# A two-layer decoder trunk on one core: the modulation products in six batches of four groups

## The chip, the core and the metric

The kernel runs on one NeuronCore of a Trainium2 chip. The metric is the device time of one execution in microseconds (us), taken as the median of several runs. TensorE is called PE here, VectorE DVE, ScalarE ACT, GpSimd POOL and SyncE SP. SP issues nearly all transfers.

## The reference, cut to what matters

```python
cond = jax.nn.silu(c)                                   # (1, 1024)
for l in range(2):
    mod = cond @ w_ada[l] + b_ada[l]                    # (1, 1024) @ (1024, 6144)
    sh_a, sc_a, gt_a, sh_f, sc_f, gt_f = jnp.split(mod[:, None, :], 6, axis=-1)
    h = rms_norm(x, g_attn[l]) * (1.0 + sc_a) + sh_a
    x = x + (1.0 + gt_a) * token_mixer(h, ...)          # 4 differential + 8 latent heads
    h = rms_norm(x, g_ffn[l]) * (1.0 + sc_f) + sh_f
    y = swiglu(h, ...) if l == 0 else moe_ffn(h, ...)   # dense, then 8 experts, top 2
    x = x + (1.0 + gt_f) * y
return rms_norm(x, g_final)
```

x is 256 tokens by 1024, c one row of 1024; all is f32. The change concerns `mod` alone: per layer one row times a matrix of 1024 x 6144, 25 MB of weights.

## The kernel before

**Weights.** All weights come as units of up to 128 x 2048 f32 (1 MB) through a ring of 11 slots (`raw`, RAW). `static_units()` lists the units in the order in which PE uses them; SP loads unit n as soon as unit n-11 is done (`unit_done`). A unit of an ordinary weight is split: ACT writes its rounded high part `w_hi` (L417, ring of 3), DVE the rest `w_lo` (L423), and PE makes three products for each pair of operands (`products`, L1239 to L1241). A unit of `w_ada` is not split; PE multiplies it as f32 (L1255).

**Modulation.** Each layer has 12 groups of 512 columns of `w_ada`: groups 0, 1 are sh_a, 2, 3 sc_a, 4, 5 gt_a, 6, 7 sh_f, 8, 9 sc_f, 10, 11 gt_f. A group is two units of four K chunks (of eight). `ada_unit` (L1247) issues four matmuls of a unit, one K chunk in each of the four 32-column tiles of the array, so that bank 7 (`ADA`) holds four partial sums in partitions 0, 32, 64 and 96. When both units are done, ACT copies the bank to `ada_p` (`ada_partials`, L560), and PE adds the partial sums with a second product (`ada_combine`): for a gate group (4, 5, 10, 11) one matmul with `selrow` that spreads the row over all partitions (L1264), else four matmuls that turn the row into columns (L1267). DVE adds the bias into `mod` or the gate (`ada_take`, L878, L876) and frees the bank with `ada_used`. The next group's first unit waits for that, so unit, copy, combine and take of the groups follow one another. After groups 3 and 9 DVE makes the scales `mod_a` (L883), for which the next normalisation waits.

**Where the groups stand.** Each engine's program is written out by hand in order. Layer 0: groups 0 to 3 at the front, before anything else on PE; groups 4 to 11 in the attention of layer 0, a unit at each of steps 0 to 15, the combine at steps 2, 4, ... 16. Layer 1: groups 0 to 9 in the dense stage, at the end of blocks j = 0 to 9; groups 10 and 11 in the attention of layer 1, units at steps 0 to 3, combines at steps 2 and 4.

**Attention** has 16 steps (two heads, one tile of 128 queries each) in a pipeline: at step s PE makes the scores of s (L1324), the combine if there is one, the transposes of the probabilities of s-2 (L1337), the values of s-3 (L1353) and the modulation units; DVE scales, adds the bias and takes the maximum (L970, L972), then, in layer 0, works a step of the relative-position bias (`bias_more`, L852, L855), takes reciprocals, the modulation and the output of s-3; ACT makes the exponentials (L621) and copies transposed probabilities (L607). At steps 11 to 13 ACT also splits weights of the output projection, DVE one step later.

**Bias table.** DVE builds it in 41 steps: two at the start of the front and 3, 3, 2 and 1 after each of the four takes (BIAS_AT, 11 in all), one after each of ten input units, as many as are left up to 31 before the rotary products, and one per attention step after that.

**Dense stage** (11 blocks j): unit A(j), the transposes of block j-1 (L1449), unit B(j), the down product C(j-1), and the modulation group, all on PE. ACT applies silu after B(j), and ACT and DVE split the units three ahead.

Of the kernel before, what the change touches and what calls it, by code (L numbers as in the profile page):

```python
# [29 lines left out]
P = 128  # L30
# [33 lines left out]
BIAS_AT = (2, 3, 3, 2, 1)  # L64
# [11 lines left out]

def static_units():
    units = []

    def ada(l, g):  # L80
        units.extend((("ada", l, g, kh), UNIT, False) for kh in range(2))

    for l in range(DEPTH):
        if l == 0:
            for g in range(4):
                ada(0, g)
# [4 lines left out]
        for g in (range(4, 12) if l == 0 else range(10, 12)):  # L91
            ada(l, g)
        units.extend((("wo", l, nh, kh), UNIT, True) for nh in range(2) for kh in range(2))
        if l == 0:
            for j in range(BLOCKS):
                units.append((("A", j), UNIT, True))
                units.append((("B", j), UNIT, True))
                if j:
                    units.append((("C", j - 1), UNIT, True))
                if j < 10:  # L100
                    ada(1, j)
            units.append((("C", BLOCKS - 1), UNIT, True))
    return units
# [25 lines left out]
def build(nc, x_in, pos_in, pos_cols, consts_in, cols_in, b_ada, rel_bias, diff_lambda, g_final, w_static, w_moe, out):  # L129
# [20 lines left out]
    with ExitStack() as ctx:  # L150
# [206 lines left out]
        ada_groups = [(0, g) for g in range(12)] + [(1, g) for g in range(12)]  # L357
# [78 lines left out]
        H_WO = [split_of[("wo", l, 0, 0)] for l in range(DEPTH)]  # L436

# [87 lines left out]
        def _(act):  # L525
# [75 lines left out]
            def attention(l):  # L601
# [7 lines left out]
                first = 4 if l == 0 else 22  # L609
                n_ada = 8 if l == 0 else 2  # L610
                for s in range(NS + 2):
                    S = NS * l + s
                    if s >= 2 and s % 2 == 0 and s // 2 <= n_ada:
                        ada_partials(first + s // 2 - 1)
# [15 lines left out]
            def layer_attention(l):  # L630
                h0 = split_of[("in", l, 0, 0)]
                if l == 0:
                    act.wait_ge(x_loaded, 16)
                    x_squares(("h", 0))
                    for G in range(4):
                        ada_partials(G)
# [66 lines left out]
            for j in range(BLOCKS):  # L703
                if j:
                    aT_hi_part(j - 1, 2, 0)
                act_hi(act, split_unit(h0 + ffn_index[("A", j)] + 3))
# [4 lines left out]
                if j < 10:  # L711
                    ada_partials(12 + j)
# [67 lines left out]
        def _(dve):  # L780
# [87 lines left out]
            def ada_take(G):  # L868

                l, g = ada_groups[G]  # L870
                dve.wait_ge(ada_comb, G + 1)
                if g in (4, 5, 10, 11):
                    gate, row = (gate_a, gate_a_row) if g < 6 else (gate_f, gate_f_row)
                    dve.wait_ge(row, 16 * (l + 1))
                    half = gate[:, (g % 2) * NB:(g % 2 + 1) * NB]
                    nc.vector.scalar_tensor_tensor(half, ADA, 1.0, half, ALU.add, ALU.add).then_inc(ada_used, 1)  # L876
                else:
                    nc.vector.tensor_tensor(mod[:, l, 4 * g:4 * g + 4], ADA[:, 0:4], b_col[:, l, 4 * g:4 * g + 4], ALU.add).then_inc(ada_used, 1)  # L878
                if g in (3, 9):
                    k = 2 * l + (g == 9)  # L880
                    dve.wait_ge(ada_used, G + 1)
                    base, gain = (8, g_attn) if g == 3 else (32, g_ffn)
# [39 lines left out]
            def attention(l):  # L922
# [25 lines left out]
                first = 4 if l == 0 else 22  # L948
                n_ada = 8 if l == 0 else 2
                for s in range(NS + 3):  # L950
# [31 lines left out]
                    if s >= 2 and s % 2 == 0 and s // 2 <= n_ada:  # L982
                        ada_take(first + s // 2 - 1)
# [5 lines left out]
            def layer_attention(l):  # L989
# [4 lines left out]
                if l == 0:  # L994
                    bias_more(BIAS_AT[0])
                    for G in range(4):
                        ada_take(G)
                        bias_more(BIAS_AT[1 + G])
# [97 lines left out]
            for j in range(BLOCKS):  # L1096
                if j:
                    aT_lo_part(j - 1, 2, 0)
                dve_lo(dve, split_unit(h0 + ffn_index[("A", j)] + 3))
# [4 lines left out]
                if j < 10:  # L1104
                    ada_take(12 + j)
# [129 lines left out]
        def _(pe):  # L1235
# [11 lines left out]
            def ada_unit(G, kh):  # L1247

                l, g = ada_groups[G]
                u = Unit(("ada", l, g, kh))  # L1250
# [8 lines left out]
            def ada_combine(G):  # L1259

                l, g = ada_groups[G]
                pe.wait_ge(ada_part, G + 1)
                if g in (4, 5, 10, 11):
                    ins = nc.tensor.matmul(ADA, const("selrow"), ada_p[:, G % 2, :], start=True, stop=True)  # L1264
# [44 lines left out]
            def attention(l):  # L1309
# [47 lines left out]
                first = 4 if l == 0 else 22  # L1357
                n_ada = 8 if l == 0 else 2
# [3 lines left out]
                for s in range(NS + 3):  # L1362
                    if s < NS:
                        score(s)
                    if s >= 2 and s % 2 == 0 and s // 2 <= n_ada:
                        ada_combine(first + s // 2 - 1)
# [4 lines left out]
                    if s < 2 * n_ada:  # L1371
                        G = first + s // 2
                        ada_unit(G, s % 2)
# [94 lines left out]
            for G in range(4):  # L1468
                for kh in range(2):
                    ada_unit(G, kh)  # L1470
                ada_combine(G)
# [4 lines left out]
            pe.wait_ge(evacuated, fill_of[("f", 0, 3)] + 1)  # L1476
            for j in range(BLOCKS):
# [7 lines left out]
                if j < 10:  # L1485
                    for kh in range(2):
# [109 lines left out]
def _pack(inputs, np):  # L1596
# [4 lines left out]
    for name, _, _ in static_units():  # L1601
        kind = name[0]
        if kind == "ada":
            _, l, g, kh = name
            w = _chunks(f["w_ada"][l][kh * 512:(kh + 1) * 512, g * NB:(g + 1) * NB], NB)
# [57 lines left out]
```

## Time and profile before

| | before |
|---|---|
| median of 3 runs | 1517.13 us (1516.22 to 1519.15) |
| profiled execution | span 1516.8 us; no other time is given for it |
| mean granted clock of PE | 0.955 |
| PE busy | 91% of the span |
| DVE, ACT busy | 74%, 59% |
| DMA | 401 MB, mean 264 GB/s |

The profile is of one execution on the chip. "Busy" is time in which an engine had an instruction in work; matmuls overlap, so PE counts as busy while it is not at its peak. A row of the timeline gives start, duration, engine, line, what is written and read, how many instructions are merged, and in brackets how long the engine had been idle and what released it. PE counts two records for each f32 matmul. The granted clock is the share of PE's full clock (2.4 GHz) that was granted; the other level is half of it.

### The profile page before, as it was taken

The page shows a single profiled execution, that of the slowest core. Times are in us where ns is not written, and L with a number is a line of the kernel's source. Part 1 is how long each engine was busy: PE and PEld are TensorE (multiplying, and loading weights), DVE is VectorE, ACT ScalarE, POOL GpSimd, SP SyncE. Part 2 cuts the span into 40 slices and gives each one's busy share as a digit, 9 for nine tenths or more (in the row PEclk, how much of TensorE's full clock was granted, in tenths as well). Part 3 has the DMA queues.
Part 4 walks back from the last instruction along what each step waited for, and adds up shares of the span by engine and source line. Part 5 has one row for each costly group of instructions (what it writes and reads, how often), then busy time and mean ns, then how long its engine had stood idle before and what let it go on. Part 6 is the DMA issues. An engine that isn't in the chain of part 4 may idle for free.

```text
span 1516.8 us, 20536 instructions
## 1 busy us (share of the span) xinstructions
PE 1378.9 (91%) x6684; PEld 1085.2 (72%) x6684; DVE 1123.9 (74%) x1570; ACT 898.5 (59%) x1373; POOL 18.3 (1%) x29
## 2 busy tenths in 40 slices
PE   3887887999999798769999999999999999999995
PEld 1766556777776776657778878878778788777884
DVE  6896655344443534667989899899898998998987
ACT  2443444343333545655777777777777777777774
POOL 0010000000000000000000000000000000000000
PEclk9998878999999899888999999999999999999998
DMA  9744633666665444035989899899888998898980
GB/s 360 296 168 144 245 139 111 250 237 248 263 238 182 143 166 181 1 111 205 355 331 349 337 354 344 340 345 359 329 345 338 356 348 337 340 362 331 349 315 28
DMA packets 57053, 401.16 MB, mean 264 GB/s; under 512 B 6448, under 2 KB 6832, under 8 KB 9776
## 3 DMA queue, kind: packets, MB, share of 16 engines
q1 hardware_dynamic: 56720, 399.52, 70.1%
q10 hardware_dynamic: 288, 1.05, 0.2%
q8 instruction: 27, 0.44, 0.1%
q14 instruction: 18, 0.15, 0.0%
HBM read 399.49 MB, written 1.05 MB: 264 GB/s over the span
## 4 chain that ended last, share of the span: by engine, by line
PE 73%; DVE 5%; issue 3%; ACT 2%; DVEq 0%; POOL 0%; ACTq 0%; POOLq 0%
PE bank L1239 22%; PE bank L1240 21%; PE bank L1241 21%; PE bank L1527 2%; PE bank L1449 1%; PE bank L1255 1%; DVE w_lo L423 1%; PE bank L1275 1%; ACT w_hi L417 1%; PE bank L1267 1%; PE bank L1324 1%; PE bank L1539 1%; PE bank L1540 1%; ACT ada_p L560 0%; PE bank L1353 0%
## 5 line engine op out<-in xcount | busy, mean ns | idle before, releaser
L423 DVE TENSOR_TENSOR w_lo<-raw,w_hi 128x1024 fp32r<-128x1024 f32 (+2 forms) x666 | 769.2, 1206 | 116.8 <-ACT w_hi L417 116.8
L417 ACT ACTIVATE w_hi<-raw 128x1024 fp32r<-128x1024 f32 (+2 forms) x666 | 652.8, 1041 | 78.1 <-PE bank L1241 77.1
L1239 PE MATMUL bank<-w_hi,xg_hi 128*128 128x512 f32 x704 | 287.1, 408 | 3.8 <-DVE xg_lo L1180 3.8
L1240 PE MATMUL bank<-w_lo,xg_hi 128*128 128x512 f32 x704 | 279.3, 397 | 0.0
L1241 PE MATMUL bank<-w_hi,xg_lo 128*128 128x512 f32 x704 | 279.3, 397 | 0.0
L1239 PE MATMUL bank<-w_hi,TH 128*128 128x512 f32 (+2 forms) x440 | 172.9, 393 | 6.7 <-DVE w_lo L423 4.7
L1240 PE MATMUL bank<-w_lo,TH 128*128 128x512 f32 (+2 forms) x440 | 169.2, 384 | 0.0
L1241 PE MATMUL bank<-w_hi,TL 128*128 128x512 f32 (+2 forms) x440 | 168.9, 384 | 0.0
L1241 PEld LDWEIGHTS bank<-w_hi,xg_lo 128*128 128x128 f32 x704 | 132.9, 189 | 32.0
L1239 PEld LDWEIGHTS bank<-w_hi,xg_hi 128*128 128x128 f32 x704 | 133.0, 189 | 31.8 <-issue 3.9
L1240 PEld LDWEIGHTS bank<-w_lo,xg_hi 128*128 128x128 f32 x704 | 133.3, 189 | 28.1
L1239 PE MATMUL bank<-w_hi,expert_aT 128*128 128x512 f32 x352 | 140.6, 400 | 3.5 <-DVE expert_aT L1092 3.5
L1241 PE MATMUL bank<-w_hi,expert_aT 128*128 128x512 f32 x352 | 139.0, 395 | 0.0
L1240 PE MATMUL bank<-w_lo,expert_aT 128*128 128x512 f32 x352 | 139.0, 395 | 0.0
L698 ACT ACTIVATE expert_aT<-bank 128x256 fp32r<-128x256 f32 x88 | 33.9, 385 | 131.6 <-PE bank L1449 131.6
L1239 PEld LDWEIGHTS bank<-w_hi,TH 128*128 128x128 f32 x440 | 85.7, 195 | 21.6 <-DVE w_lo L423 5.1
L1241 PEld LDWEIGHTS bank<-w_hi,TL 128*128 128x128 f32 x440 | 85.2, 194 | 14.5
L1240 PEld LDWEIGHTS bank<-w_lo,TH 128*128 128x128 f32 x440 | 85.6, 194 | 13.9 <-issue 0.5
L692 ACT ACTIVATE silu<-bank 128x256 f32<-128x256 f32 x110 | 41.3, 386 | 88.6 <-PE bank L1241 88.6
L1255 PE MATMUL bank<-raw,cond_rep 128*32 128x512 f32 x384 | 60.3, 731 | 25.9 <-DMA raw<-in_w_static 16.7
L1239 PEld LDWEIGHTS bank<-w_hi,expert_aT 128*128 128x128 f32 x352 | 66.1, 188 | 22.2 <-issue 6.9
L1241 PEld LDWEIGHTS bank<-w_hi,expert_aT 128*128 128x128 f32 x352 | 66.1, 188 | 16.2
(232 smaller groups left out, 1323.2 us busy)
## 6 DMA issues: line engine op xcount, KB each, us to landing
raw<-in_w_moe SPq DMA_DIRECT2D x266, 1024.0 KB, 4.8
raw<-in_w_static SPq DMA_DIRECT2D x103, 1024.0 KB, 4.9
raw<-in_w_static SPq DMA_DIRECT2D x8, 576.0 KB, 3.9
raw<-in_w_static SPq DMA_DIRECT2D x4, 768.0 KB, 17.2
x<-in_x SPq DMA_DIRECT2D x1, 1024.0 KB, 8.3
out<-xn SPq DMA_DIRECT2D x2, 512.0 KB, 2.7
gate_a<-in_b_ada ACTq DMA_DIRECT2D x1, 512.0 KB, 8.7
gate_f<-in_b_ada ACTq DMA_DIRECT2D x1, 512.0 KB, 12.0
```

Of the source, the lines that this page charges most:

```text
L417: nc.scalar.activation(w_hi[:, u.hi_slot, hs], raw[:, u.slot, cs], ACT.Copy).then_inc(hi_ready, 1)
L423: nc.vector.tensor_tensor(w_lo[:, u.slot, cs], raw[:, u.slot, cs], w_hi[:, u.hi_slot, hs].bitcast(F32), ALU.subtract).then_inc(lo_ready, 1)
L692: nc.scalar.activation(silu[:, t, :], b[:, 0:FB], ACT.Silu).then_inc(silu_done, 1)
L698: nc.scalar.activation(aT[tiles][0][:, j % 2, 0:w], b[:, 0:w], ACT.Copy).then_inc(aT_hi_ready, 1)
L1239: nc.tensor.matmul(dst, hi, wh, start=first, stop=False)
L1240: nc.tensor.matmul(dst, hi, wl, start=False, stop=False)
L1241: return nc.tensor.matmul(dst, lo, wh, start=False, stop=last)
L1255: ins = nc.tensor.matmul(ADA[32 * k:32 * k + 32, :], cond_rep[:, 4 * kh + k, :], raw[:, u.slot, k * NB:(k + 1) * NB], start=(kh == 0), sto ...
L1267: ins = nc.tensor.matmul(ADA[:, c:c + 1], ada_p[:, G % 2, c * P:(c + 1) * P], const("selrow")[:, 0:1], start=True, stop=True)
L1275: ins = nc.tensor.transpose(bank[4 + f % 3][0:rows, i * P:(i + 1) * P], src, ident)
L1324: ins = nc.tensor.matmul(dst, q_[:, hh * SEQ + t * P:hh * SEQ + (t + 1) * P], k_[:, hh * SEQ:hh * SEQ + n], start=True, stop=True)
L1527: ins = nc.tensor.matmul(dst, part[:, t, c * P:(c + 1) * P], slot_of[:, t, :], start=(n == 0), stop=(n == 5))
```

## The change

The unit order and the work of a unit change. A layer's 12 groups become three batches of four (b = 0, 1, 2). A batch is eight units, one for each K chunk k; a unit now holds that chunk for all four groups of the batch, and each group has one column tile of the array, which accumulates over the eight units in bank 7. After the eighth unit ACT copies the bank once. The copy then holds the four groups' complete rows in partitions 0, 32, 64 and 96. One combine "cols" turns all four rows into columns (four matmuls with every 32nd column of the identity), and for a gate group a further combine spreads its row with 32 rows of `selrow`. So a layer has three copies, three "cols" combines and, as before, four gate combines; it had 12 copies and eight column combines.

Units and combines also stand elsewhere. Front: eight units, then copy and "cols" of batch (0, 0); ten bias steps before the take, none after it. Attention 0: units at steps 0 to 5 and 10 to 15 (2, 2, 1, 1, 1, 1 each time), copies at steps 6 and 17, combines at steps 7, 8, 9 and 18. Dense stage, whose places are numbered 2j (after the transposes of block j) and 2j+1 (after the down product): the two gate combines of batch (0, 2) at places 1 and 3; units of batches (1, 0) and (1, 1) at places 5 to 9 and 13 to 17 (2, 2, 2, 1, 1); copies in blocks 5 and 9; combines at places 11, 19, 21 and after the last down product. Attention 1: the eight units of batch (1, 2) at steps 0 to 7, copy at step 8, combines at steps 9, 10 and 11. Layer 1 thus has 16 of its units in the dense stage, where it had 20, and eight in attention, where it had four.

```diff
-BIAS_AT = (2, 3, 3, 2, 1)
+BIAS_FRONT = 10
...
+ADA_UNITS = 8
+ADA_ATTENTION = {0: (2, 2, 1, 1, 1, 1, 0, 0, 0, 0, 2, 2, 1, 1, 1, 1), 1: (1,) * 8}
+ADA_DENSE = {5: 2, 6: 2, 7: 2, 8: 1, 9: 1, 13: 2, 14: 2, 15: 2, 16: 1, 17: 1}
...
+        DENSE_STAGES = {1: (0, 2, 2), 3: (0, 2, 3), 11: (1, 0, "cols"), 19: (1, 1, "cols"), 21: (1, 1, 0)}
+        DENSE_TAKES = {1: (0, 2, 2), 2: (0, 2, 3), 6: (1, 0, "cols"), 10: (1, 1, "cols")}
...
-            def ada_partials(G):
-
-                act.wait_ge(unit_done, Unit(("ada", *ada_groups[G], 1)).done)
-                wait(act, ada_comb, G - 1)
-                nc.scalar.activation(ada_p[:, G % 2, :], ADA, ACT.Copy).then_inc(ada_part, 1)
+            def ada_partials(l, b):
+
+                i = ada_batches.index((l, b))
+                act.wait_ge(unit_done, Unit(("ada", l, b, ADA_UNITS - 1)).done)
+                if i >= 2:
+                    act.wait_ge(ada_comb, ada_last[ada_batches[i - 2]])
+                nc.scalar.activation(ada_p[:, i % 2, :], ADA, ACT.Copy).then_inc(ada_part, 1)
...
-                first = 4 if l == 0 else 22
-                n_ada = 8 if l == 0 else 2
+                copies = {6: (0, 1), 17: (0, 2)} if l == 0 else {8: (1, 2)}
...
+                if stage == "cols":
+                    nc.vector.tensor_tensor(mod[:, l, 16 * b:16 * b + 16].rearrange("p (g c) -> p c g", c=4),
+                                            ADA[:, 0:16].rearrange("p (c g) -> p c g", c=4),
+                                            b_col[:, l, 16 * b:16 * b + 16].rearrange("p (g c) -> p c g", c=4), ALU.add).then_inc(ada_used, 1)
...
+                takes = ({7: (0, 1, "cols"), 8: (0, 1, 0), 9: (0, 1, 1), 18: (0, 2, "cols")} if l == 0 else
+                         {9: (1, 2, "cols"), 10: (1, 2, 2), 11: (1, 2, 3)})
...
-                    bias_more(BIAS_AT[0])
-                    for G in range(4):
-                        ada_take(G)
-                        bias_more(BIAS_AT[1 + G])
+                    bias_more(BIAS_FRONT)
+                    ada_take(0, 0, "cols")
...
             aT_lo_part(BLOCKS - 1, 2, 0)
+            ada_take(1, 1, 0)
             dve.wait_ge(unit_done, Unit(("C", BLOCKS - 1)).done)
             gated_add(gate_f, [(b, b // 2, slice((b % 2) * NB, (b % 2 + 1) * NB)) for b in range(4)], FFN_ADDED)
+            ada_take(1, 1, 1)
...
-                if kh == 0:
-                    wait(pe, ada_used, G)
-                for k in range(4):
-                    ins = nc.tensor.matmul(ADA[32 * k:32 * k + 32, :], cond_rep[:, 4 * kh + k, :], raw[:, u.slot, k * NB:(k + 1) * NB],
-                                           start=(kh == 0), stop=(kh == 1), tile_position=(0, 32 * k))
+                if k == 0 and (l, b) != (0, 0):
+                    pe.wait_ge(ada_used, ada_last[ada_batches[ada_batches.index((l, b)) - 1]])
+                for g in range(4):
+                    ins = nc.tensor.matmul(ADA[32 * g:32 * g + 32, :], cond_rep[:, k, :], raw[:, u.slot, g * NB:(g + 1) * NB],
+                                           start=(k == 0), stop=(k == ADA_UNITS - 1), tile_position=(0, 32 * g))
...
+                if stage == "cols":
+                    pe.wait_ge(ada_part, i + 1)
+                    for c in range(4):
+                        ins = nc.tensor.matmul(ADA[:, 4 * c:4 * c + 4], part[:, c * P:(c + 1) * P], ident[:, ::32], start=True, stop=True)
                 else:
-                    for c in range(4):
-                        ins = nc.tensor.matmul(ADA[:, c:c + 1], ada_p[:, G % 2, c * P:(c + 1) * P], const("selrow")[:, 0:1], start=True, stop=True)
+                    pe.wait_ge(ada_used, ada_stage[(l, b, stage)] - 1)
+                    rows = slice(32 * stage, 32 * stage + 32)
+                    ins = nc.tensor.matmul(ADA, const("selrow")[rows, :], part[rows, :], start=True, stop=True)
                 ins.then_inc(ada_comb, 1)
...
             for j in range(BLOCKS):
                 up_half(j, 0, 2, Unit(("A", j)), chunk, 0)
                 if j:
                     transpose_act(j - 1, 2, 0, 0)
+                dense_point(2 * j)
                 up_half(j, 1, 2, Unit(("B", j)), chunk, 0)
...
-                if j < 10:
-                    for kh in range(2):
-                        ada_unit(12 + j, kh)
-                    ada_combine(12 + j)
+                dense_point(2 * j + 1)
             down(BLOCKS - 1, 2, Unit(("C", BLOCKS - 1)), 0)
+            ada_combine(1, 1, 1)
```

## Rows read from the trace of the kernel before

**Rows 1.** The page's chain that ended last: shares of the span by engine.

```profile
PE 73%; DVE 5%; issue 3%; ACT 2%; DVEq 0%; POOL 0%; ACTq 0%; POOLq 0%
```

**Rows 2.** Busy time by stage: attention 0, dense stage. Columns: stage, length, busy (instructions) per engine.

```profile
core 0: us, PE busy (x) PEld busy (x) DVE busy (x) ACT busy (x) POOL busy (x), PEclk, DMA share, GB/s
138.93:216.77 77.84, 67.71 (x376) 40.22 (x376) 47.72 (x116) 35.82 (x111) 0.01 (x1) 0.82 0.61 216
259.79:492.52 232.73, 222.45 (x1064) 167.72 (x1064) 94.97 (x112) 83.83 (x109) 0.00 (x0) 0.98 0.62 231
```

**Rows 3.** Timeline of the dense stage: one modulation group and the next weight matmul.

```profile
316.25 1.92 PE L1255 MATMUL bank<-raw,cond_rep 128*32 128x512 f32 x16
...
318.89 1.05 PE L1267 MATMUL bank<-consts,ada_p 128*128 128x1 f32 x8 [0.72 <-ACT ada_p L560]
...
319.81 0.48 PE L1239 MATMUL bank<-w_hi,TH 128*128 128x512 f32 x1
```

**Rows 4.** Timeline of the dense stage: the first group and the matmuls after it.

```profile
272.65 1.92 PE L1255 MATMUL bank<-raw,cond_rep 128*32 128x512 f32 x16
...
276.76 0.48 PE L1239 MATMUL bank<-w_hi,TH 128*128 128x512 f32 x1
...
277.34 0.63 PE L1241 MATMUL bank<-w_hi,TL 128*128 128x512 f32 x1
...
280.72 0.39 PE L1240 MATMUL bank<-w_lo,TH 128*128 128x512 f32 x1
280.95 0.39 PE L1241 MATMUL bank<-w_hi,TL 128*128 128x512 f32 x1
```

**Rows 5.** Timeline of the dense stage: a gate combine; the last block's first matmul.

```profile
360.37 1.12 PE L1264 MATMUL bank<-ada_p,consts 128*128 128x512 f32 x2 [0.72 <-ACT ada_p L560]
...
485.06 0.50 PE L1239 MATMUL bank<-w_hi,dense_aT 128*128 128x512 f32 x1 [2.52 <-DVE dense_aT L1092]
```

**Rows 6.** Timeline of DVE at the front: first bias step, last take, first split.

```profile
20.86 0.25 DVE L852 TENSOR_SCALAR far<-dist 128x384 bf16<-128x384 bf16 x1
...
46.85 0.16 DVE L878 TENSOR_TENSOR mod<-bank,cols 128x4 f32<-128x4 f32 x1 [1.57 <-PE bank L1267]
...
49.54 0.42 DVE L899 CAST TH<-h 128x512 fp32r<-128x512 f32 x1
```

**Rows 7.** Timeline of DVE: the wait amid the rotary products of layer 0.

```profile
129.01 0.50 DVE L1028 COPY kfull<-mkv 128x256 f32<-128x256 f32 x2 [0.32 <-ACT vm L593]
```

**Rows 8.** Timeline of attention 0: PE at steps 2, 3; DVE at steps 5 to 10.

```profile
142.17 1.13 PE L1324 MATMUL bank<-dT 64*128 64x256 f32 x4
...
147.56 1.93 PE L1255 MATMUL bank<-raw,cond_rep 128*32 128x512 f32 x8 [2.10 <-DVE gate_a L876]
...
160.55 0.69 DVE L970 SCALAR_TENSOR_TENSOR probs<-bank,consts 128x512 f32<-128x512 f32 x1 [1.53 <-PE bank L1324]
...
166.14 0.61 DVE L945 SCALAR_TENSOR_TENSOR o<-bank,rec_lam,o 128x128 f32<-128x128 f32 x2
...
178.83 0.42 DVE L970 SCALAR_TENSOR_TENSOR probs<-bank,bias 128x256 f32<-128x256 f32 x1
```

**Rows 9.** Timeline of attention 1: PE at the scores of steps 2, 5, 8.

```profile
589.10 1.13 PE L1324 MATMUL bank<-dT 64*128 64x256 f32 x4
...
599.62 1.03 PE L1324 MATMUL bank<-mT 96*128 96x256 f32 x4
...
605.07 0.66 PE L1324 MATMUL bank<-mT 96*128 96x128 f32 x4
```

**Rows 10.** Busy time by stretch: front, three of attention 0, expert stage (columns: rows 2).

```profile
14.00:50.00 36.00, 25.45 (x112) 12.80 (x112) 30.92 (x81) 7.54 (x15) 0.90 (x2) 1.00 1.02 420
...
147.50:153.00 5.50, 5.44 (x22) 2.75 (x26) 1.43 (x3) 0.41 (x2) 0.00 (x0) 0.50 0.47 153
154.00:181.00 27.00, 22.87 (x162) 14.80 (x159) 19.52 (x55) 12.00 (x43) 0.00 (x0) 0.99 0.73 259
182.00:201.00 19.00, 19.00 (x76) 11.36 (x79) 7.49 (x17) 8.31 (x21) 0.00 (x0) 0.50 0.46 160
...
700.00:725.00 25.00, 25.00 (x112) 20.15 (x111) 21.74 (x24) 17.58 (x24) 0.00 (x0) 1.00 0.90 333
```

More of the change, by code:

```diff
@@ L90, in static_units @@
         units.append((("ukv", l), UNIT, True))
-        for g in (range(4, 12) if l == 0 else range(10, 12)):
-            ada(l, g)
+        for items in ada_in_attention(l).values():
+            ada(items)
         units.extend((("wo", l, nh, kh), UNIT, True) for nh in range(2) for kh in range(2))
@@ L355, in build @@
         rms = {e: i for i, e in enumerate([("h", 0), ("lat", 0), ("sub", 0), ("f", 0), ("h", 1), ("lat", 1), ("sub", 1), ("f", 1), ("final", 1)])}
-        ada_groups = [(0, g) for g in range(12)] + [(1, g) for g in range(12)]
+        ada_batches = [(l, b) for l in range(DEPTH) for b in range(3)]
+        ada_gates = {0: (), 1: (0, 1), 2: (2, 3)}
+        ada_stages = [(*batch, stage) for batch in ada_batches for stage in ("cols", *ada_gates[batch[1]])]
+        ada_stage = {name: i + 1 for i, name in enumerate(ada_stages)}
+        ada_last = {batch: max(n for (l, b, _), n in ada_stage.items() if (l, b) == batch) for batch in ada_batches}
         steps = []
@@ L705, in _ @@
                     aT_hi_part(j - 1, 2, 0)
+                if j in (5, 9):
+                    ada_partials(1, (j - 5) // 4)
                 act_hi(act, split_unit(h0 + ffn_index[("A", j)] + 3))
@@ L866, in bias_more, with ada_take @@
                     next(bias_work)
[L868 to L873, printed above, removed]
+            def ada_take(l, b, stage):
+                n = ada_stage[(l, b, stage)]
+                dve.wait_ge(ada_comb, n)
+                if stage == "cols":
+                    nc.vector.tensor_tensor(mod[:, l, 16 * b:16 * b + 16].rearrange("p (g c) -> p c g", c=4),
+                                            ADA[:, 0:16].rearrange("p (c g) -> p c g", c=4),
+                                            b_col[:, l, 16 * b:16 * b + 16].rearrange("p (g c) -> p c g", c=4), ALU.add).then_inc(ada_used, 1)
+                else:
+                    gate, row = (gate_a, gate_a_row) if b == 1 else (gate_f, gate_f_row)
                     dve.wait_ge(row, 16 * (l + 1))
-                    half = gate[:, (g % 2) * NB:(g % 2 + 1) * NB]
+                    half = gate[:, (stage % 2) * NB:(stage % 2 + 1) * NB]
                     nc.vector.scalar_tensor_tensor(half, ADA, 1.0, half, ALU.add, ALU.add).then_inc(ada_used, 1)
[L877 to L882, printed above, removed]
+                if stage == "cols" and b != 1:
+                    k = 2 * l + (b == 2)
+                    dve.wait_ge(ada_used, n)
+                    base, gain = (8, g_attn) if b == 0 else (32, g_ffn)
                     nc.vector.scalar_tensor_tensor(mod_a[:, k, :], mod[:, l, base:base + 8], 1.0, gain[:, l, :], ALU.add, ALU.mult).then_inc(mod_ready, 1)
@@ L981, in attention @@
                         nc.vector.reciprocal(rec[:, s - 1, :], psum_p[:, s - 1, :]).then_inc(recip, 1)
-                    if s >= 2 and s % 2 == 0 and s // 2 <= n_ada:
-                        ada_take(first + s // 2 - 1)
+                    if s in takes:
+                        ada_take(*takes[s])
                     if s >= 3:
@@ L1355, in values @@
                     ins.then_inc(pv_done, 1)
-                first = 4 if l == 0 else 22
-                n_ada = 8 if l == 0 else 2
+                in_step = ada_in_attention(l)
+                combines = ({7: (0, 1, "cols"), 8: (0, 1, 0), 9: (0, 1, 1), 18: (0, 2, "cols")} if l == 0 else
+                            {9: (1, 2, "cols"), 10: (1, 2, 2), 11: (1, 2, 3)})
                 pe.wait_ge(acc_act, acc_free[acc_of[("v", l)]][1])
@@ L1364, in attention @@
                         score(s)
-                    if s >= 2 and s % 2 == 0 and s // 2 <= n_ada:
-                        ada_combine(first + s // 2 - 1)
+                    if s in combines:
+                        ada_combine(*combines[s])
                     if 2 <= s < NS + 2:
@@ L1370, in attention @@
                         values(s - 3)
-                    if s < 2 * n_ada:
-                        G = first + s // 2
-                        ada_unit(G, s % 2)
+                    for item in in_step.get(s, []):
+                        ada_unit(*item)
             def layer_attention(l):
@@ L1467, in _ @@
             pe.wait_ge(cond_ready, 1)
-            for G in range(4):
-                for kh in range(2):
-                    ada_unit(G, kh)
-                ada_combine(G)
+            for k in range(ADA_UNITS):
+                ada_unit(0, 0, k)
+            ada_combine(0, 0, "cols")
             layer_attention(0)
@@ L1476, in _, with dense_point @@
             pe.wait_ge(evacuated, fill_of[("f", 0, 3)] + 1)
+            in_dense = ada_in_dense()
+            def dense_point(point):
+                for item in in_dense.get(point, []):
+                    ada_unit(*item)
+                if point in DENSE_STAGES:
+                    ada_combine(*DENSE_STAGES[point])
             for j in range(BLOCKS):
```

57 lines of the change are left out of this document (30 added, 27 removed).

## The prediction

> **What bounds the kernel now.** I read the chain that ended last, then busy time by stage, then the timeline around each batch of modulation products. TensorE (PE) is 73% of the chain [rows 1]. The chain is listed only from 249.6 us on; what stands before it I follow in the timeline. Two stages matter. In the dense feed-forward stage of layer 0 PE is busy 222 of 233 us, while VectorE (DVE) and ScalarE (ACT) are below half [rows 2]: whatever leaves PE's stream there shortens the stage. In attention of layer 0 no engine is full (PE 68, DVE 48, ACT 36 of 78 us), and the granted clock is 0.82: PE, DVE and ACT hand each step to one another. Attention of layer 1 is the same loop without bias steps.
>
> What one modulation group costs in the dense stage stands in [rows 3]: two units in 1.92 us, then PE waits 0.72 us until ACT has copied the bank, then the combine, and the next weight matmul starts 3.56 us after the first unit did. Nothing covers the copy. There are ten such groups.
>
> **Dense stage.** Removed: nine stretches of 3.56 us and the first, 272.65 to 276.76, of 4.11 [rows 3, 4]: 36.2 us. Put back: 16 units at 0.96 (1.92 / 2, [rows 3]): 15.4. A unit keeps its four matmuls and their form; that eight of them accumulate in a bank and not two is not shown, but nothing in a unit's price could grow with it. Two "cols" combines, four matmuls each as now: 2 x 1.05 = 2.1 [rows 3]. Four gate combines: two, after blocks 0 and 1, lie on the path. The rows have only the 128-row form, at 1.12 us [rows 5]; the new one has 32 rows. It lies between 0.96, the price of a unit, which streams as many columns, and 1.12; I take 1.12, its own operation: 2.2. The third falls into the 2.52 us in which PE waits for the last block's activations [rows 5]; the fourth follows the last matmul, while PE waits for the residual adds. Both cost nothing; without that cover 2.2. Sum: 36.2 - 19.7 = 16.5 us.
>
> After the first group eight matmuls take 3.38 us, 0.42 apart, where the next follows at 0.23 [rows 4]: the lower of the two clock levels, 1.2 GHz, after four microseconds of waiting and narrow work. No such stretch is left, so 8 x 0.2 = 1.6 us go as well: 18 us. The copies (ACT, blocks 5 and 9) and takes (DVE) come a block behind their products, and both engines stay below half: neither is late next. The term's range is 15 to 19.
>
> **The queue of weights (SP).** Units are loaded in PE's order, each when the unit eleven before is done, so SP never waits on something that PE reaches later; POOL has no part. What changes is density. From the first product after C(1) to the eighth, PE consumes 14 units of 1.05 MB; a block is (360.37 - 318.89) / 2 = 20.7 us from combine to combine [rows 3, 5], without its group 17.1, a weight unit a third of that, so 6 x 5.7 + 8 x 0.96 = 42 us: 350 GB/s, against 231 on average now [rows 2]. The queues gave 420 GB/s at the start and 333 in the expert stage [rows 10], and eleven units stand ready. I take zero.
>
> **Front.** Four rounds of units, copy, combine and take become one. But DVE builds ten bias steps first. Between the take at 46.85 and the first split at 49.54 lie 0.3 us of the take's own work and one such step, 2.4 us; so the take comes at 20.86 + 10 x 2.4 = 44.9 and not at 46.85 [rows 6]. PE, with units landing each 2.5 us at 420 GB/s [rows 10], is done by about 40. And that bias step no longer stands ahead of the first split. So the stage behind it starts up to 3 us earlier. The step comes back before the rotary products, where DVE waits only 0.32 us now [rows 7], so most of its 2.4 us is paid there. Left: 0.5 us (0 to 3).
>
> **Attention 0.** Removed from the loop: eight copies, eight combines and eight takes, each of which makes PE wait for ACT behind the exponentials and for DVE behind a bias step. Added: one unit more at steps 0 and 1 each; copies at steps 6 and 17; combines at 7, 8, 9 and 18. Step 2's scores start 2 x 0.96 us later than 142.17 and end at 145.2, where DVE takes them up. From there DVE's own work sets the pace: a pair of steps takes it 160.55 to 166.75, 6.2 us [rows 8]. Four pairs and three takes (0.16, 0.69, 0.69) make 26.3: step 10 begins on DVE at 171.5 and not at 178.83. The combines at 8 and 9 each wait for the take before them on DVE, in order behind that step's softmax and bias step, 2 to 3 us of idle PE; behind it stand transposes and values for which DVE is not waiting yet.
>
> From step 10 PE sets the pace. A step without a unit is (605.07 - 599.62) / 3 = 1.82 us [rows 9]; six of them, eight units and three closing steps make 10.9 + 7.7 + 5.5 = 24.1 us at full clock: the stage would end at 195.6 and not 216.8, 21.2 us earlier. The copy at step 17 lies beside the transposes; the combine at 18 costs 1 us at most, and the wait of the combine at 16 goes. But the clock: now 24.5 us of this stage run at a granted clock of 0.50 [rows 10], the first of them after a wait of 2.1 us [rows 8]; at double price they cost 12.2 us. The waits of steps 8 and 9 are as long as that, so I keep the same amount of half-clock time: 21.2 - 12.2 = 9 us gained (0 to 21).
>
> The rows show the clock down for 19 us although PE is busy in all of them [rows 10]. The Trainium skill, "TensorE: Matmul & The Clock Gate", section "HAM oscillation — how this bites in real kernels", has a kernel whose every burst starts at the half clock because a wait stands ahead of each. By that rule the waits of steps 8 and 9 speak against this change; that is rival C.
>
> **Attention 1.** Four more units, and one "cols" combine more. Steps 0 and 1 are unchanged. From 589.10 six steps of 1.82 + 0.96 reach step 8 at 605.8, against 605.07 now, since the waits for two copies and two takes go [rows 9]. Combines at steps 9 to 11 add 1.05 + 2 x 1.12 = 3.3. Loss: 4 us (1 if the weight splits of steps 12 to 14 hide it, 6 if each combine waits for DVE as in attention 0).
>
> **Sum.** 18 + 0.5 + 9 - 4 = 23.5 us. The profiled span is 1516.8 us, and the page gives no other time for that execution; the median of the runs is 0.3 above, which I carry: 1494 us.
>
> **Rivals.**
> A, attention 0 stays at full clock, since the copy no longer stands in front of PE: 12.2 us more, 1482. For it: 154 to 181 us ran at 0.99 with a unit in each step [rows 10]. Against: the waits at steps 8 and 9.
> B, the transfers become the bound where the products stand close: at 333 GB/s [rows 10] 14 units take 44 us and not 42, at 300 49; two such places lose 4 to 14 us, about 1503. Against: 420 GB/s at the start and eleven units in hand.
> C, slower: attention 0 runs at 1.2 GHz throughout, as its PE has waits and narrow products only. Its PE work is 16 x 1.82 + 15.4 + 4.3 + 5.5 = 54.3 us; at half clock 108.6 against 77.8, so 30.8 lost and not 9 gained: 1534. At full clock the change gains 18 + 0.5 + 21.2 - 4 = 35.7, and each microsecond of work done at half clock costs one: it decides from 36 of the 54 us on. Against: 154 to 181 were at full clock in the same loop.
> That the change does less than it says has little room: the copies and combines that go can be counted in the diff.
>
> **How the numbers follow.** Forecast 0.60, A 0.22, B 0.10, C 0.08. The forecast's own range is 1486 to 1504 (attention 0 gains 0 to 14, dense 15 to 19, attention 1 loses 1 to 6). Range: 1477 to 1506; A and B are in it; C and A's lower edge, some 0.15, are out. A measurement of this kernel tells 0.2%, 3 us, from no change. Forecast, A and B are faster, 0.92; of C 0.02 falls within 3 us and 0.06 above.
>
> **What would show it.** Right: no idle of PE between units and weight matmuls in the dense stage, its length 214 to 218 us; six copies by ACT and not 24; step 10 of attention 0 some 7 us earlier; a granted clock of 0.8 to 0.9 there; attention 1 some 4 us longer. Wrong: idle of PE for transfers between the sixth and the twelfth dense weight unit (B); a granted clock near 1.0 (A) or near 0.5 (C) in attention 0; weight splits that PE waits for in a dense block without products.

## The result, and the profile after

1490.55 us, median of 4 runs (1490.29 to 1490.77), against 1516.85 for the kernel before (4 runs beside them): ratio 0.9824, 95% interval 0.981 to 0.9838, some 26 us faster. The profiled execution has a span of 1488.8 us against 1516.8: 28.0 us less, where 23.5 were forecast. By stage, from one event to the same event in both traces: front 0.7 less (first score 138.93, then 138.19), attention 0 to its first residual add 17.3 less (96.92 to 79.62), dense 17.9 less (232.73 to 214.82), attention 1 to its first residual add **8.2 more** (63.30 to 71.54), the other stages together 0.3 less.

The page of the kernel after: the chain that ended last, by engine, as [rows 1]. Then, from the view of groups by line, the operations that changed (busy time, mean ns of one, idle time ahead and its cause).

```profile
PE 74%; DVE 5%; issue 3%; ACT 2%; DVEq 0%; POOL 0%; ACTq 0%; POOLq 0%
...
L1286 PE MATMUL bank<-raw,cond_rep 128*32 128x512 f32 x384 | 54.7, 664 | 22.7 <-DMA raw<-in_w_static 22.7
L1301 PE MATMUL bank<-ada_p,consts 32*128 32x512 f32 x16 | 11.2, 784 | 2.9 <-DVE mod L903 2.9
L1297 PE MATMUL bank<-consts,ada_p 128*128 128x4 f32 x48 | 6.7, 262 | 0.7 <-ACT ada_p L592 0.7
L592 ACT ACTIVATE ada_p<-bank 128x512 f32<-128x512 f32 x6 | 3.5, 587 | 17.0 <-PE bank L1286 17.0
```

ACT makes six copies, and PE waits 0.7 us for all of them together, in the front. Ahead of its units PE now waits only for weights to arrive, 22.7 us in all, at the start of the front.

Busy time by stretch in the kernel after (columns as in [rows 2]): attention 0 from its first score to its last values, its stretch at half clock, the dense stage, attention 1 to its first residual add, and two stretches of it. The second fence is attention 1 of the kernel before.

```profile
138.19:201.10 62.91, 57.81 (x356) 36.89 (x356) 45.85 (x113) 32.63 (x105) 1.83 (x2) 0.86 0.66 268
163.00:176.50 13.50, 13.50 (x51) 8.99 (x54) 7.16 (x19) 4.94 (x23) 0.00 (x0) 0.50 0.00 0
241.76:456.58 214.82, 213.13 (x987) 160.35 (x987) 93.88 (x106) 78.98 (x101) 0.00 (x0) 0.98 0.63 228
550.06:621.60 71.54, 65.44 (x349) 48.65 (x350) 41.60 (x95) 38.95 (x116) 1.84 (x2) 0.81 0.36 133
552.30:575.00 22.70, 22.70 (x165) 14.81 (x164) 14.05 (x40) 12.62 (x44) 0.00 (x0) 1.00 0.95 361
576.00:593.00 17.00, 17.00 (x59) 12.99 (x59) 9.61 (x20) 10.33 (x32) 0.00 (x0) 0.50 0.01 6
```

```profile
585.86:649.16 63.30, 52.83 (x309) 41.37 (x310) 41.01 (x92) 38.24 (x116) 1.83 (x2) 0.92 0.23 84
585.86:628.50 42.64, 35.03 (x234) 26.02 (x235) 32.20 (x78) 29.95 (x96) 0.00 (x0) 1.00 0.27 100
```

Attention 1 is where to look. Before, its first 42.6 us ran at 1.00. After, PE is busy without a gap from 552.3 to 593, and from 576.0 on it runs at 0.50, the lower of the two levels. Its timeline around that point ("..." marks rows left out):

```profile
572.67 0.95 PE L1297 MATMUL bank<-consts,ada_p 128*128 128x4 f32 x8
...
575.08 1.25 PE L1301 MATMUL bank<-ada_p,consts 32*128 32x512 f32 x2
576.26 0.69 PE L1371 MATMUL bank<-consts,probs 128*128 128x128 f32 x2
576.74 1.81 PE L1387 MATMUL bank<-vm,pT 128*128 128x64 f32 x8
...
579.63 2.07 PE L1301 MATMUL bank<-ada_p,consts 32*128 32x512 f32 x2
```

No wait of PE stands in it. The clock falls at the end of the first gate combine; the second, at half clock, takes 2.07 us. In attention 0 the fall comes behind the wait that the prediction named, at step 8, and the gate combine after it. Three rows of PE, then DVE at steps 9 and 10:

```profile
162.11 1.30 PE L1301 MATMUL bank<-ada_p,consts 32*128 32x512 f32 x2 [2.90 <-DVE mod L903]
...
167.38 2.07 PE L1301 MATMUL bank<-ada_p,consts 32*128 32x512 f32 x2
...
196.34 0.66 PE L1371 MATMUL bank<-consts,probs 128*128 128x128 f32 x4 [2.09 <-ACT probs L652]
...
167.49 0.69 DVE L1002 SCALAR_TENSOR_TENSOR probs<-bank,consts 128x512 f32<-128x512 f32 x1 [1.45 <-PE bank L1358]
...
172.49 0.42 DVE L1002 SCALAR_TENSOR_TENSOR probs<-bank,bias 128x256 f32<-128x256 f32 x1 [0.85 <-PE bank L1358]
```

### The profile page after: what moved, and what is told of

Its sections match the earlier page's. It is cut to its first block, busy times and chain, and to the rows that moved or that the text cites. A ratio compares the mean times of both kernels' runs of the same rounds, so it can differ in the third digit from the quotient of the medians.

```text
span 1488.8 us, 20312 instructions
## 1 busy us (share of the span) xinstructions
PE 1363.4 (92%) x6604; PEld 1072.4 (72%) x6604; DVE 1121.9 (75%) x1560; ACT 889.7 (60%) x1355; POOL 18.7 (1%) x29
## 3 DMA queue, kind: packets, MB, share of 16 engines
q1 hardware_dynamic: 56720, 399.52, 71.5%
q10 hardware_dynamic: 288, 1.05, 0.2%
HBM read 399.49 MB, written 1.05 MB: 269 GB/s over the span
## 4 chain that ended last, share of the span: by engine, by line
PE 74%; DVE 5%; issue 3%; ACT 2%; DVEq 0%; POOL 0%; ACTq 0%; POOLq 0%
PE bank L1271 22%; PE bank L1272 22%; PE bank L1273 21%; PE bank L1286 2%; PE bank L1483 2%; PE bank L1567 1%; DVE w_lo L450 1%; PE bank L1309 1%; PE bank L1358 1%; PE bank L1387 1%; ACT w_hi L444 1%; PE bank L1579 1%; PE bank L1580 1%; PE bank L1371 0%; ACT h L600 0%
## 5 line engine op out<-in xcount | busy, mean ns | idle before, releaser
L1271 PE MATMUL bank<-w_hi,TH 128*128 128x512 f32 (+2 forms) x440 | 171.5, 390 | 6.5 <-DVE w_lo L450 4.3
L1272 PEld LDWEIGHTS bank<-w_lo,expert_aT 128*128 128x128 f32 x352 | 66.1, 188 | 15.3
## 6 DMA issues: line engine op xcount, KB each, us to landing
raw<-in_w_static SPq DMA_DIRECT2D x8, 576.0 KB, 4.5
```

What stands on the lines that cost most here:

```text
L1271: nc.tensor.matmul(dst, hi, wh, start=first, stop=False)
L1272: nc.tensor.matmul(dst, hi, wl, start=False, stop=False)
```

## The experiments

Each starts from the changed kernel, and the text before a diff names what the diff leaves out; "..." marks cuts. What they had to tell apart: whether waits or the form of some operation brings the clock down, and whether the terms of the dense stage and the front are what the prediction took them for. The first four ran on one chip, where the kernel before had 1518.35 us, the next three on one with 1517.33, the last three on one with 1516.76. The changed kernel itself ran beside the second group only, so the others are compared with it by their ratio to the kernel before. Each has one trace, of one of its executions.

**e1_gates_late.** Combines (PE) and takes (DVE) of layer 1's last batch, the same edit in both programs:

```diff
-{9: (1, 2, "cols"), 10: (1, 2, 2), 11: (1, 2, 3)}
+{9: (1, 2, "cols"), 16: (1, 2, 2), 17: (1, 2, 3)}
```

> Attention 1 of the changed kernel runs at half clock from 576.0 to 593.0, 17 us, although PE does not wait there; it begins at the gate combines. Here the two gate combines of layer 1 move from steps 10 and 11 to steps 16 and 17, where PE waits for probabilities; the cols combine stays at step 9. Theory G (the 32-row gate combines bring the clock down): full clock through steps 9 to 15, 17 x 0.5 = 8.5 us less, 1482 us (1480 to 1485). Rival C (the cols combine with its 4-column matmuls does it): the clock falls at the same place, only the 2.3 us of the gate combines leave the stream, 1488 us (1486 to 1491).

1487.59 us (1484.15 to 1489.81), ratio 0.9792 (0.9774 to 0.9809). In its profile the clock stays up where it fell before, with the cols combine still at step 9, and although PE waits there 1.50 and 1.34 us:

```profile
575.00:592.00 17.00, 14.15 (x99) 12.13 (x98) 14.36 (x35) 15.53 (x49) 0.00 (x0) 1.00 0.24 92
```

Attention 1 takes 67.4 us and not 71.5: theory G by place, but only half of its gain, since the clock now falls at the moved combines. The median lies in rival C's range and not in G's; what speaks for G is the place alone. The trace is of the slowest of the four executions (1489.81), and attention 0, unaltered, ran 20.5 us at half clock in it and not 13.5.

**e2_combines_late.** All three, in both programs:

```diff
-{9: (1, 2, "cols"), 10: (1, 2, 2), 11: (1, 2, 3)}
+{15: (1, 2, "cols"), 16: (1, 2, 2), 17: (1, 2, 3)}
```

> All three combines of layer 1's last batch move from steps 9 to 11 to steps 15 to 17. Theory N (combines, of either kind, amid the narrow steps 9 to 11 bring the clock down): full clock from 576 to 593, and 3.3 us of combines fall into the waits of the closing steps: 1481 us (1479 to 1484), attention 1 as long as in the kernel before or shorter. Rival L (the steps of this loop bring it down by themselves once the waits for copies are gone, since they have few columns and rows): the clock falls near 576 all the same, 1488 us or more.

1487.49 us (1486.94 to 1488.94), ratio 0.9802 (0.9785 to 0.9818); attention 1 takes 68.1.

```profile
571.00:586.00 15.00, 13.34 (x91) 11.24 (x90) 12.45 (x28) 13.87 (x45) 0.00 (x0) 1.00 0.29 121
```

The steps without combines stay at full clock, so rival L falls. The time lies 3.5 us above theory N's range: the first gate combine waits 2.34 us for DVE's take, and the clock falls at steps 15 and 16, the first time at the cols combine, which is not of the 32-row form.

**e3_spread0.** Combines and takes of attention 0, and the places of its units:

```diff
-{7: (0, 1, "cols"), 8: (0, 1, 0), 9: (0, 1, 1), 18: (0, 2, "cols")}
+{7: (0, 1, "cols"), 9: (0, 1, 0), 11: (0, 1, 1), 18: (0, 2, "cols")}
-ADA_ATTENTION = {0: (2, 2, 1, 1, 1, 1, 0, 0, 0, 0, 2, 2, 1, 1, 1, 1), ...
+ADA_ATTENTION = {0: (2, 2, 1, 1, 1, 1, 0, 0, 0, 0, 0, 0, 2, 2, 2, 2), ...
```

> Attention 0: the gate combines move from steps 8 and 9 to 9 and 11, and the third batch's eight units from steps 10 to 15 to steps 12 to 15, two each, so that no combine stands behind a take that DVE has yet to reach. In the changed kernel PE waits 2.90 us at step 8 and runs at half clock from 163.0 to 176.5. Theory W (the wait brings the clock down): no wait over 2 us there, full clock, 3 to 7 us less, 1484 to 1488 us. Rival N (the combines bring it down, wait or no wait): the clock falls after the cols combine of step 7 or the gate combine of step 9 all the same, 1489 to 1493 us.

1486.16 us (1481.58 to 1488.12), ratio 0.9794 (0.9778 to 0.981). The wait of 2.90 us is gone, two of 0.74 and 1.33 us stand in its place, and the clock falls all the same, later and for 10 us, behind the second gate combine at 166.42:

```profile
156.00:167.50 11.50, 9.43 (x59) 6.86 (x59) 11.22 (x33) 6.33 (x27) 0.00 (x0) 1.00 0.34 141
167.75:177.75 10.00, 10.00 (x40) 5.86 (x39) 5.58 (x11) 7.14 (x18) 0.00 (x0) 0.50 0.13 34
```

By time theory W, by mechanism not: the wait of 2.90 us is not needed for the fall. The trace is of the fastest of the four executions (1481.58); how long half clock lasted in the others is not known.

**e4_copy_at_once.** Dense stage; not shown in the diff: ACT copies at the end of blocks 4 and 8, DVE takes in blocks 5 and 9.

```diff
-DENSE_STAGES = {1: ..., 3: ..., 11: (1, 0, "cols"), 19: (1, 1, "cols"), 21: (1, 1, 0)}
+DENSE_STAGES = {1: ..., 3: ..., 9: (1, 0, "cols"), 17: (1, 1, "cols"), 21: (1, 1, 0)}
```

> Dense stage: copy, cols combine and take of batches 0 and 1 of layer 1 follow their last unit at once, as every group did in the kernel before. Theory of the prediction (PE waits openly for the copy): two waits of 0.7 to 0.8 us come back behind the last units and nothing else, 1492 us. Rival (the wait with narrow work on both sides also brings the clock down, as after the first group of the kernel before): two stretches at half clock more, 1495 to 1498 us. Rival (ACT was never in the way): no difference, 1490.5 us.

1488.98 us (1485.4 to 1490.59), ratio 0.9812 (0.9795 to 0.9828): not to be told from the changed kernel, so the time decides nothing between the theories. In the trace, of the fastest execution (1485.4), both waits are there, at the size of [rows 3], and no fall of the clock behind them (the first of the two):

```profile
330.46 1.07 PE L1286 MATMUL bank<-raw,cond_rep 128*32 128x512 f32 x8
...
332.25 1.05 PE L1297 MATMUL bank<-consts,ada_p 128*128 128x4 f32 x8 [0.72 <-ACT ada_p L592]
```

The stage is 1.5 us shorter for all that (213.33): in the changed kernel half clock reaches 3 us into the stage and comes back for 3.25 us at the last block; here neither happened.

**after_again.** The changed kernel, unaltered.

> The changed kernel, unaltered, beside the experiments. Theory: its stretches at half clock in attention 0 (13.5 us after the wait at step 8) and attention 1 (17 us from the gate combines on) come from its order of work and recur; 1490 us on every run, within 1 us. Rival: which stretches fall to half clock differs from run to run, as the runs of the first four experiments, spread over 4 to 6 us each, suggest; then its runs spread from 1484 to 1492 us.

1490.53 us (1489.77 to 1493.09), ratio 0.9825 (0.9812 to 0.9839). The two stretches at half clock recur at the same times, 163.0 to 176.5 and 576.0 to 593.0. The theory holds but for its bound: one run lies 2.6 us above the median. But the same code of attention 0 ran 17 us at half clock in e4, 20.5 in e1 and 24 in e6.

**e5_gate128.** The gate combine with all rows:

```diff
-rows = slice(32 * stage, 32 * stage + 32)
-ins = nc.tensor.matmul(ADA, const("selrow")[rows, :], part[rows, :], ...)
+ins = nc.tensor.matmul(ADA, ident[:, 32 * stage:32 * stage + 1].to_broadcast([P, P]), part, ...)
```

> The gate combines use all 128 rows, as in the kernel before (one column of the identity, repeated, picks the row), at the same places. Theory G32 (it is the 32-row form that brings the clock down in attention 1): full clock from step 10 of attention 1 on, 1482 us; and in attention 0 at most the stretch behind the 2.9 us wait at half clock. Rival N (any combine amid those narrow steps does): half clock from 26 to 28 us after the start of attention 1 as in the changed kernel, no difference in time over 2 us.

**1479.64 us** (1478.15 to 1480.22), ratio 0.9752 (0.9737 to 0.9767): 11 us below the changed kernel, by another form of one matmul whose duration at full clock is the same, 1.12 us. Attention 0 behind the wait of 2.90 us, then attention 1:

```profile
161.25:167.75 6.50, 6.50 (x19) 4.37 (x18) 4.19 (x10) 1.15 (x5) 0.00 (x0) 0.50 0.01 3
...
543.18:587.75 44.57, 39.26 (x268) 27.03 (x268) 32.04 (x76) 29.34 (x93) 0.00 (x0) 1.00 0.50 189
543.18:609.25 66.07, 57.63 (x349) 43.17 (x350) 41.49 (x95) 38.42 (x116) 1.83 (x2) 0.92 0.38 144
```

In attention 1 theory G32 holds; the time is 2.4 us below its forecast. In attention 0 the clock still falls behind the wait, for half as long.

**e6_dense_all.** Not shown in the diff: copies, combines and takes move with the units; those of the last batch stand in attention 1, the combines at steps 3, 8 and 13.

```diff
-ADA_ATTENTION = {0: ..., 1: (1,) * 8}
-ADA_DENSE = {5: 2, 6: 2, 7: 2, 8: 1, 9: 1, 13: 2, 14: 2, 15: 2, 16: 1, 17: 1}
+ADA_ATTENTION = {0: ..., 1: ()}
+ADA_DENSE = {5: 3, 6: 3, 7: 2, 11: 3, 12: 3, 13: 2, 21: 8}
```

> The eight units of layer 1's last batch move from attention 1 into the dense stage, ahead of its last block, where PE waits 1.5 to 2.5 us for activations; their copy and combines stay in attention 1, at steps 3, 8 and 13, and the other batches close up. Theory N: units cost 8 x 0.96 less 1.5 to 2.5 of wait in the dense stage, 5 to 6 us, and attention 1 without units and with single combines stays at full clock, 62 to 65 us to its first residual add where the changed kernel takes 71.5: 1486 to 1489 us. Rival U (the units are what keeps the clock up, and a combine without units beside it brings it down): half clock from step 3 or 8 on, attention 1 70 us or more, 1495 us.

1485.65 us (1483.47 to 1491.27), ratio 0.9786 (0.9771 to 0.9801). The dense stage takes 5.4 us more, attention 1 9.9 less:

```profile
246.60:466.83 220.23, 218.81 (x1052) 161.70 (x1052) 94.20 (x108) 78.92 (x102) 0.00 (x0) 0.99 0.65 244
560.02:621.63 61.61, 52.38 (x285) 43.74 (x286) 41.29 (x94) 37.75 (x115) 1.84 (x2) 0.86 0.05 18
161.00:185.00 24.00, 21.84 (x80) 12.69 (x84) 11.35 (x31) 8.79 (x34) 0.00 (x0) 0.50 0.28 108
```

The first two are near what theory N has. But attention 1 was not all at full clock: from 564.0 on it ran at half for 6.5 us, at the cols combine of step 3; rival U had a stage of 70 us or more. Eight units in a row cost PE no wait for a transfer. The last row is attention 0, whose code was not touched: 24 us at half clock, in the one run of 1491.27. The same stage had 13.5 in the changed kernel (twice) and in e2, 17 in e4, 20.5 in e1. That this is what spreads the runs of one kernel over up to 8 us is likely and not shown, since only one run of each was traced.

**e7_gate128_spread0.** The edits of e5 and e3 together.

> Gate combines with all 128 rows, and in attention 0 the combines at steps 7, 9 and 11 with the third batch at steps 12 to 15, so that no wait of 2.9 us stands at step 8. With 32 rows and the wait 13.5 us of attention 0 ran at half clock from step 8 on, with 32 rows and no such wait 10, with 128 rows and the wait 6.75. Theory (rows and wait each bring the clock down): no stretch at half clock between 155 and 190, attention 0 about 54 us to its last values against 57.5, 1476 us (1474 to 1479). Rival (the loop there falls to half clock anyway once DVE sets its pace): 6 us or more at half clock, 1480 us.

**1472.56 us** (1471.95 to 1473.50), ratio 0.9708 (0.9695 to 0.9722): faster than both kernels, and 1.4 us below the range of its own theory. Both loops run at full clock:

```profile
138.72:190.50 51.78, 48.93 (x356) 31.47 (x356) 45.54 (x113) 32.60 (x105) 0.85 (x2) 1.00 0.70 285
538.62:583.50 44.88, 39.26 (x268) 27.05 (x268) 32.06 (x76) 29.64 (x93) 0.00 (x0) 1.00 0.50 188
```

**e8_front6.** On e7; six bias steps ahead of the first take and not ten:

```diff
-BIAS_FRONT = 10
+BIAS_FRONT = 6
```

> As e7_gate128_spread0, with 6 bias steps ahead of DVE's first take and not 10. Theory of the prediction (a bias step taken out of the front comes back before the rotary products, where DVE has no slack): the first weight matmul starts up to 9 us earlier, attention 0 starts within 1.5 us of the same time, the same time within 2 us. Rival (the front waits for the take, and DVE has room for four steps among the projections): attention 0 starts 3 to 8 us earlier, and the time falls by as much. Rival (weights are not there earlier): first weight matmul as now, four steps more before the rotary products, up to 9 us slower.

1477.39 us (1475.85 to 1479.93), ratio 0.9737 (0.9723 to 0.9752): 4.8 us slower than e7. The theory had 2 us at most; the last rival had up to 9, but with the first weight matmul where it was. That matmul comes 7.9 us earlier (52.75 to 44.82), and attention 0 starts 2.6 us later (138.72 to 141.32), since PE waits for the rotary products:

```profile
44.82 0.69 PE L1271 MATMUL bank<-w_hi,TH 128*128 128x384 f32 x1 [4.14 <-DVE w_lo L450]
...
134.22 3.65 PE L1308 MATMUL bank<-consts,qfull 128*96 128x128 f32 x16 [15.18 <-DVE qfull L952]
...
171.16 2.08 PE L1300 MATMUL bank<-ada_p,consts 128*128 128x512 f32 x2 [1.48 <-DVE gate_a L910]
```

In e7 the wait for the rotary products is 5.77. DVE sets the front: it worked 22.09 of the 26 us from 20 to 46 here, 25.26 in e7, and paid the steps later. The trace is of the slowest execution (1479.93, 6.4 us behind e7's). In it attention 0, the same code as in e7, also takes 5.3 us more to its first residual add (74.69 against 69.36), with 13.5 us at half clock that e7 had not. There the clock fell at 170.25, in the wait of 1.48 us of the last row, ahead of the second gate combine; e7 has the same wait and no fall. How much of the 4.8 us is the front and how much this is open.

**e9_att1_32rows.** On e7, the 32-row form back in attention 1 alone:

```diff
+if (l, b) == (1, 2):
+    ins = nc.tensor.matmul(ADA, const("selrow")[rows, :], part[rows, :], ...)
+else:
     ins = nc.tensor.matmul(ADA, ident[:, 32 * stage:32 * stage + 1].to_broadcast([P, P]), part, ...)
```

> As e7_gate128_spread0, but the two gate combines in attention 1 alone go back to the 32-row form. Theory (the 32-row form at steps 10 and 11 brings the clock down): 13 to 17 us at half clock again from 26 to 28 us after the start of attention 1, its first residual add at 70 to 71.5 us after that start against 66, 4 to 5.5 us slower than e7_gate128_spread0. Rival (a matter of how the stage falls, not of the rows): full clock there, no difference over 2 us.

1476.67 us (1476.30 to 1477.33), ratio 0.9737 (0.9722 to 0.9752): 4.1 us slower than e7 (1472.56), beside it on the same chip; all its executions lie above all of e7's. Two stretches of e9, the first of them also in e7, then the second gate combine of each, e9 and e7:

```profile
565.25:579.00 13.75, 13.75 (x47) 10.12 (x47) 8.56 (x17) 8.46 (x22) 0.00 (x0) 0.50 0.00 0
537.60:607.58 69.98, 63.87 (x349) 47.25 (x350) 41.60 (x94) 38.75 (x115) 1.84 (x2) 0.83 0.35 136
```

```profile
565.25:579.00 13.75, 10.88 (x70) 8.62 (x69) 11.86 (x26) 12.17 (x34) 0.00 (x0) 1.00 0.00 2
```

```profile
565.66 2.07 PE L1302 MATMUL bank<-ada_p,consts 32*128 32x512 f32 x2
```

```profile
566.39 1.12 PE L1300 MATMUL bank<-ada_p,consts 128*128 128x512 f32 x2
```

In both kernels the first gate combine begins 25.0 us after the stage's first score, at a clock of 1.00, and what stands around it is the same. Only the two matmuls differ: the theory stands. They differ in two things at once, the rows read (32 or 128) and the operand held in the array (rows of `selrow` or a repeated column of the identity); no run separates these two. Over all profiles, the clock fell at or behind the gate combine of step 10 in each of five with the 32-row form at steps 10 and 11 (the changed kernel twice, e3, e4, e9), and in none of five without it there (e1, e2, e5, e7, e8).

## Why the prediction came out as it did

Forecast were 1494 us, measured 1490.55. Of the signs that the prediction named, the length of the dense stage (214.8 us), the six copies and the clock of attention 0 (0.86) came as said; step 10 of attention 0 came 6.3 us earlier, near the 7 forecast; attention 1 grew by twice the 4 us forecast.

**Dense stage: right.** 18 us were forecast, 17.9 measured. Its parts in the kernel after, first from the chain in order of time (gate combine, two units, one unit), then from the timeline ahead of the last block:

```profile
272.90 1.05 PE bank L1301 x2
291.13 1.85 PE bank L1286 x16
...
320.30 1.00 PE bank L1286 x8
```

```profile
449.12 0.50 PE L1271 MATMUL bank<-w_hi,dense_aT 128*128 128x512 f32 x1 [1.48 <-DVE dense_aT L1122]
```

A unit costs 0.93 to 1.00 against 0.96, the gate combine on the path 1.05 against 1.12, and the copy, put back by e4, 0.72 each time. The gate combine in front of the last block lies in the wait there, as forecast: of 2.52 us [rows 5] 1.48 are left.

**Transfers: right.** They cost nothing; PE waits for no transfer in the dense stage, even with eight units in a row (e6). Rival B falls.

**Front: right**, 0.7 us against 0.5. The take came at 45.51 (44.9 forecast) and the first split 2.6 us earlier, at 46.98, of which 0.7 us were left at the first score of attention 0. e8 shows the same from the other side: bias steps taken out of the front were paid ahead of the rotary products.

**Attention 0: the step that failed** is "I keep the same amount of half-clock time". Forecast was a gain of 9 us in the loop; the loop gained 14.9 (77.84 to 62.91), and 2.4 more came behind it, up to the first residual add, where the forecast had nothing. The first half of the step's reasoning held in the main: step 10 on DVE at 172.49 (forecast 171.5), step 8 behind a wait of 2.90 us (forecast 2 to 3). The second wait, at step 9, did not come: its combine, at 167.38, follows the work before it without a gap. And half clock lasted 13.5 us and some 4 at the end, and not 24.5.

Of the 13.5 us, 9.5 lie ahead of 172.49, in the time that the sum had given to DVE. Half clock there was not free: DVE waited 1.45 and 0.85 us for the scores of steps 9 and 10 (the rows shown above). But step 10 came only 1.0 us later than forecast, and the forecast charged 12.2 for the clock on top. By the same sum with what the trace shows: 172.49 + 24.1 + 2.09 of wait for probabilities + 4 us for 8 us at half clock = 202.7; the last values end at 201.0. This sum does not separate clock from order. From the stage's first score to step 10 on DVE this kernel takes 34.3 us; e5, with the same order and 6.5 us at half clock, 32.9; e7, at full clock and with the gate takes at steps 9 and 11, 29.9.

**Attention 1: the other mis-sized term.** Forecast were 4 us lost, measured 8.2, outside the 1 to 6 that the forecast allowed. The 3.3 us of combines were priced at full clock. With the 128-row form the clock holds until the closing steps, and the same work costs 2.8 (66.07 in e5 less 63.30); the other 5.5 come with the 17 us at half clock that follow the 32-row combines. The forecast bounded the price of the new form, 0.96 to 1.12, and that price was right, 1.12 at full clock; what the form does to everything behind it was in no bound.

The two errors have opposite signs: attention 0 gained 8.3 us more than forecast, attention 1 lost 4.2 more. That they half cancel, so that the sum is 23.5 against 28.0, is luck.

**Rivals.** A had the place of its 12.2 us right: e7 takes 10.3 us less than the changed kernel from the first score of attention 0 to its first residual add (69.36 and 79.62), but by another form and another order. C's turning point was never near: 17.5 us of the loop at half clock, where 36 were needed.

In e5, 6.5 us at half clock follow the wait of 2.90 us. The Trainium skill, "TensorE: Matmul & The Clock Gate", section "HAM oscillation — how this bites in real kernels", describes a kernel in which a wait ahead of each burst, longer than the one here, brings the clock down, so that every burst starts at half. The row of e5 agrees with that in the order of events. Attention 1 does not: the fall at 576.0 follows 22.70 us in which PE was busy for all 22.70, and in e1 waits of 1.50 and 1.34 us bring none.

Open: why the 32-row form brings the clock down; what brings it down in attention 0, where it also fell in e8 with 128 rows and no wait over 1.48 us; and why that stretch lasted 13.5 us in some executions and 24 in others.

## What to carry to other kernels

Price an operation twice: by its own duration, and by the clock of what stands behind it. Two combines of 1.1 us cost 4.1 us more here (e9) than the same two in another form of the same duration. Charge half clock in full only to time that PE sets; where another engine sets the pace, charge what reaches that engine (here DVE's waits of 1.45 and 0.85 us, within 9.5 us at half clock). Moving a copy out from under PE's wait paid that wait in the dense stage; look then for where the next in-order engine, here DVE, is late.

## What was not expected of the hardware

The granted clock fell from 1.00 to 0.50 while PE was busy without a gap, at or behind a matmul of the form 32x512, and not behind 128x512 in the same place (e9 and e7). The four cases of attention 0: 32 rows with a wait of 2.90 us, 13.5 to 24 us at half clock; 32 rows with shorter waits, 10; 128 rows with the wait, 6.5; 128 rows with shorter waits, none (e7, e9), though e8, with the same loop, had 13.5. So the form is not the only cause there. Nor does one 32-row combine by itself suffice: behind those of e6, at steps 8 and 13 of attention 1, the clock stayed up, and so it did behind the first two in the dense stage of the changed kernel. And the clock falls in other places that have no gate combine near, in the kernel before too: there it is at half from 629 to 639 us, in the closing steps of attention 1.
